# Scores of block 2's attentions from operands split in high and low parts and stacked over 128 partitions

## The chip, the core and the metric

The kernel runs on one NeuronCore of a Trainium2 chip. Five engines work from their own queues: TensorE (PE) multiplies into PSUM, VectorE (DVE) and ScalarE (ACT) work on SBUF and PSUM, GpSimd (POOL) does little here, and SyncE (SP) issues the transfers of the weights. Each engine takes its instructions in the written order; semaphores order the engines among each other. The metric is the time of one execution on the device in microseconds. Less is better.

## What is computed

Two transformer blocks run in a row on 256 tokens of width 1024, in float32. Block 1 has two layers (a gated recurrence and a stick-breaking attention, then a dense feed-forward layer or a mixture of eight experts) and is not touched. Block 2 has two layers. Each projects the tokens and 256 context tokens, runs attentions and projects back. This is what matters here:

```python
def global_gqa(q, k, v, k_ctx, v_ctx):              # layer 0: 8 query heads, 2 key heads, 512 keys
    ...
        sc = jnp.einsum('bqkgd,bnkd->bkgqn', q_blk, k_all).astype(jnp.float32) * scale
        p = jax.nn.softmax(sc, axis=-1).astype(v_all.dtype)
        return jnp.einsum('bkgqn,bnkd->bqkgd', p, v_all)

def context_attention(q_ctx, k_ctx, v_ctx, ...):    # layer 0: the context's own queries, 256 keys

def windowed_gqa(q, k, v, k_ctx, v_ctx, sink_logit):
    ...
        s_loc = jnp.where(m, s_loc, NEG_INF)        # layer 1: 256 keys in a window, 256 context keys, a sink
        p = jax.nn.softmax(jnp.concatenate([s_loc, s_ctx, s_sink], axis=-1), axis=-1)

def neighbourhood_attention(q, k, v, k_ctx, v_ctx, rpb):
    ...                                             # layer 1: 8 heads with keys of their own and a position bias
        p = jax.nn.softmax(jnp.concatenate([s_loc, s_ctx], axis=-1), axis=-1)
```

A head is 64 wide, so a product of scores sums over 64 numbers. Query and key are normed (and most of them rotated) before the scores.

## The kernel before

Values stand transposed: channels on the 128 partitions, tokens along the free dimension. `proj` holds the projections of block 2, 512 columns for 128 channels (256 tokens, then 256 context tokens). Two heads of 64 share a chunk of 128 partitions, and a head's query is its half of the partitions.

The big products run as `mm3`: weights and activations are split in a high part of type fp32r and the rest, and three matmuls of the fp32r kind replace one of float32. ScalarE copies the high part, VectorE subtracts it. The projections of block 2 (`project2`) work so, 13 panels of weights per layer.

The scores don't: in `attend` (the function of that name stands in each engine's part) they are plain float32 matmuls over 64 partitions. `attention_units(layer)` lists 32 units per layer, one for a head and 128 queries. Layer 0's come in fours: two with 512 keys, two (the context's own) with 256. Layer 1's units all have 512 keys: units 0 to 15 are the windowed attention, 16 to 31 the neighbourhood attention. Each score matmul of layer 1 is made in two halves of 256 keys, in two banks.

The units run in a pipeline that each engine's loop writes out by hand:

- TensorE at step i: scores of unit i (it waits until the exponentials of unit i-2 have left the bank), transposes of the probabilities of unit i-2 (four of 128x128, or two; L1079), product with the values of unit i-3.
- VectorE at step i: the mask in layer 1 (L2395, and L2399 copies the sink for the windowed units), the maximum of unit i (L2390 in layer 0, L2402 in layer 1), its negative (L2391, L2403, signalled as `max_ready`), the reciprocal of the sum of unit i-1 (L2409), the scaling of its probabilities (L2410), and the gating of the output of unit i-4 (L2415). Nearly every one waits for the one ahead of it.
- ScalarE at step i: in layer 1 a copy of the context scores, the copy of the transposed probabilities of unit i-2, then the exponentials of unit i, which wait for `max_ready`; in layer 0 the exponentials come ahead of the copy.

L386 is `mm`, the helper of nearly all matmuls, and L1141 is `f`, the helper of all ScalarE's operations.

Between the projections and the units, layer 0 runs `hyena` (a long convolution: eight groups of transposes that ScalarE copies into `yT`, then spectra that VectorE multiplies, with the products of the conditioning panels in between on TensorE). Layer 1's `project2` norms queries and keys on VectorE and ScalarE while TensorE multiplies the next panels.

## Time and profile before

| | us |
|---|---|
| median of 3 runs (2615.28 to 2623.82) | 2621.21 |
| the profiled execution | 2622.54 |
| its span, first to last instruction | 2620.7 |
| units of layer 0, first scores to last gating (2207.83 to 2283.57) | 75.74 |
| units of layer 1, first mask to last gating (2494.14 to 2586.46) | 92.32 |

The profiled execution lasted 1.84 us longer than its span, and 1.33 us longer than the median. The page gives each engine's busy share, and the chain of work that ended last: followed back from the last instruction, at each step to what released it.
### The profile page before, as it was taken

How to read it: one execution, taken by the hardware profiler on the slowest of the kernel's cores; microseconds unless marked ns; L12 is line 12 of the kernel's file. 1: busy time of each engine (PE TensorE's matmuls, PEld its weight loads, DVE VectorE, ACT ScalarE, POOL GpSimd, SP SyncE). 2: the span in 40 equal slices, each digit the busy share in tenths (PEclk: the TensorE clock that was granted, in tenths of full speed). 3: DMA queues.
4: the chain of work that ended last, by engine and by line, in shares of the span. 5: the costliest groups of instructions: out<-in, count | busy, mean ns of one | idle time of the engine just before them, and what ended most of it. 6: DMA issues, size and time to landing. Idle time of an engine off the chain costs nothing.

```text
span 2620.7 us, 34792 instructions
## 1 busy us (share of the span) xinstructions
PE 2455.6 (94%) x13668; PEld 2024.2 (77%) x13681; DVE 1735.7 (66%) x1665; ACT 1317.0 (50%) x1303; POOL 31.7 (1%) x25
## 2 busy tenths in 40 slices
PE   6898999988986999999999999999979998988998
PEld 6898999988985888888888888887448734538967
DVE  5764544467545888888888888886366434616684
ACT  6454434354724767676767777775232201403353
POOL 0100000001000000000000000000000000000000
PEclk9999999989987999999999999999989999999989
DMA  6234455433433989898989999998602222042200
GB/s 238 94 132 145 159 179 180 173 113 113 142 132 115 372 332 375 331 374 331 374 331 366 341 352 352 355 351 334 232 33 81 97 97 96 7 91 81 97 1 17
DMA packets 81633, 531.50 MB, mean 203 GB/s; under 512 B 16919, under 2 KB 17080, under 8 KB 17336
## 3 DMA queue, kind: packets, MB, share of 16 engines
q1 hardware_dynamic: 71856, 523.11, 53.3%
q10 hardware_dynamic: 9672, 6.88, 1.4%
q8 instruction: 80, 1.31, 0.2%
q14 instruction: 25, 0.20, 0.0%
HBM read 528.90 MB, written 1.05 MB: 202 GB/s over the span
## 4 chain that ended last, share of the span: by engine, by line
PE 81%; DVE 10%; ACT 4%; issue 2%; ACTq 1%; DMA 1%; SPq 0%; DVEq 0%
PE ps L386 79%; ACT arena L1141 1%; PE ps L1079 1%; ACTq L1632 1%; ACT B_high L1141 1%; PE ps L804 1%; DVE ring_low L1752 1%; DVE h_parts L2267 1%; DVE arena L1859 1%; DVE arena L1866 1%; ACT L1141 1%; DVE arena L1876 1%; ACT P_high L1141 0%; DVE arena L1851 0%; DMA ring<-panels 0%
## 5 line engine op out<-in xcount | busy, mean ns | idle before, releaser
L2084 DVE TENSOR_TENSOR ring_low<-ring,M_high 128x2048 fp32r<-128x2048 f32 x336 | 760.8, 2290 | 124.8 <-ACT M_high L1141 113.1
L1141 ACT ACTIVATE M_high<-ring 128x2048 fp32r<-128x2048 f32 x336 | 631.2, 1908 | 3.1 <-DMA ring<-panels 3.0
L386 PE MATMUL ps<-M_high,xe_parts 128*128 128x512 f32 x1792 | 600.4, 397 | 2.4 <-DVE xe_parts L2095 2.4
L386 PEld LDWEIGHTS ps<-M_high,xe_parts 128*128 128x128 f32 x1792 | 337.2, 188 | 70.2 <-DVE xe_parts L2095 2.6
L386 PE MATMUL ps<-ring_low,xe_parts 128*128 128x512 f32 x896 | 350.3, 391 | 0.0
L1141 ACT ACTIVATE arena<-ps 128x256 f32<-128x256 f32 (+3 forms) x237 | 115.2, 486 | 299.8 <-PE ps L386 268.0
L386 PE MATMUL ps<-h_parts,B_high 128*128 128x256 f32 x1024 | 193.5, 291 | 21.0 <-DVE ring_low L1752 13.4
L386 PE MATMUL ps<-h_parts,ring_low 128*128 128x256 f32 x704 | 204.3, 290 | 0.0
L386 PEld LDWEIGHTS ps<-ring_low,xe_parts 128*128 128x128 f32 x896 | 169.1, 189 | 32.4
L386 PEld LDWEIGHTS ps<-h_parts,B_high 128*128 128x128 f32 x1024 | 164.9, 198 | 22.8 <-DVE ring_low L1752 14.1
L386 PE MATMUL ps<-M_high,hid_high 128*128 128x512 f32 x448 | 175.9, 393 | 2.1 <-DVE hid_low L2090 2.1
L386 PE MATMUL ps<-M_high,hid_low 128*128 128x512 f32 x448 | 174.4, 389 | 0.0
L386 PE MATMUL ps<-ring_low,hid_high 128*128 128x512 f32 x448 | 174.3, 389 | 0.0
L386 PE MATMUL ps<-y_parts,ring_low 128*128 128x256 f32 (+1 forms) x496 | 167.4, 338 | 0.0
L1956 DVE TENSOR_TENSOR W_low<-ring,W_high 128x2048 fp32r<-128x2048 f32 x42 | 96.2, 2292 | 74.1 <-ACT W_high L1141 74.1
L1752 DVE TENSOR_TENSOR ring_low<-ring,B_high 128x2048 fp32r<-128x2048 f32 x40 | 91.0, 2291 | 76.0 <-ACT B_high L1141 75.5
L386 PEld LDWEIGHTS ps<-h_parts,ring_low 128*128 128x128 f32 x704 | 140.6, 200 | 0.0
L1141 ACT ACTIVATE hid_high<-ps 128x256 fp32r<-128x256 f32 x112 | 43.1, 384 | 178.5 <-PE ps L804 177.8
L386 PE MATMUL ps<-h_high,W_high 128*128 128x256 f32 x448 | 128.5, 287 | 4.0 <-DVE h_low L1730 4.0
L386 PE MATMUL ps<-h_low,W_high 128*128 128x256 f32 x448 | 128.0, 286 | 0.0
L386 PE MATMUL ps<-h_high,W_low 128*128 128x256 f32 x448 | 128.0, 286 | 0.0
L1141 ACT ACTIVATE W_high<-ring 128x2048 fp32r<-128x2048 f32 x42 | 80.1, 1909 | 82.0 <-PE ps L386 82.0
(249 smaller groups left out, 4401.1 us busy)
## 6 DMA issues: line engine op xcount, KB each, us to landing
ring<-panels SPq DMA_DIRECT2D x496, 1024.0 KB, 4.8
arena<-rpb ACTq DMA_DIRECT2D x32, 64.0 KB, 6.4
cst<-consts SPq DMA_DIRECT2D x1, 1760.5 KB, 8.8
xT<-x SPq DMA_DIRECT2D x1, 1024.0 KB, 4.8
cT<-ctx ACTq DMA_DIRECT2D x1, 1024.0 KB, 7.8
arena<-dft ACTq DMA_DIRECT2D x1, 1024.0 KB
y<-xT ACTq DMA_DIRECT2D x1, 1024.0 KB, 3.9
proj<-w ACTq DMA_DIRECT2D x1, 512.0 KB
```

What stands on the lines that cost most here:

```text
L386: return nc.tensor.matmul(o, w, m, start=start, stop=stop, skip_group_check=skip)
L804: last = nc.tensor.transpose(bank(2 + s % 2)[:, k * P:(k + 1) * P], hd[s % 2][:, k * P:(k + 1) * P], K(K_ID))
L1079: last = nc.tensor.transpose(bank(2 + i % 2)[:, c * P:(c + 1) * P], probs(i - 2)[:, c * P:(c + 1) * P], K(K_ID))
L1141: return nc.scalar.activation(o, i, fn, **kw)
L1632: act.dma_start(dst.rearrange("p (a b) -> p a b", a=4), src) \
L1752: V.tensor_tensor(wide_low(q, 0, PW), ring[:, (q % RING) * PW:(q % RING + 1) * PW], proj_high(i).bitcast(F32), ALU.subtract).then_inc(sem( ...
L1859: signal(V.tensor_tensor(v(E[lv % 2]), v(b), v(b)[:, :, B - 1:B].to_broadcast([P, 512 // B, 2 * B]), ALU.subtract), "level_exponent_ready")
L1866: signal(V.tensor_tensor(w(X), w(q), w(E[lv % 2]), ALU.mult), "level_q_ready")
L1876: step(V.reciprocal(lf, lf))
L1956: V.tensor_tensor(split(W_low, p, 0, PW), ring[:, (p % RING) * PW:(p % RING + 1) * PW], split(W_high, p, 0, PW).bitcast(F32), ALU.subtract ...
L2084: V.tensor_tensor(wide_low(q, 0, PW), ring[:, (q % RING) * PW:(q % RING + 1) * PW], moe_high(q, 0, PW).bitcast(F32), ALU.subtract).then_in ...
L2267: V.scalar_tensor_tensor(h_parts[:, k, a], h3[:, k, a], ada(layer, 2 * k + s, 2 * k + s + 1), y_parts[:, k, a].bitcast(F32), ALU.add, ALU. ...
```

## The change

Each product of scores becomes two matmuls of the fp32r kind over 128 partitions. With q = qh + ql and k = kh + kl, high and rest, one operand pair is stacked as [qh; ql] (64 partitions each, in an order that depends on the half) against a key tile of which both halves hold kh, the other the same queries against a tile of which both halves hold kl; their sum is the whole product. In the neighbourhood attention it is the queries that are doubled: [qh; qh] and [ql; ql] against [kh; kl].

The stacked tiles lie over memory that is free by then: `Stacks[0]` over the chunks of the convolution in `proj`, `Stacks[1]` over `hT`, `Window_keys` over `cT`, `Window_queries` over the unused context halves in `proj`. They are made by new helpers: ScalarE copies the high part (`keys_high`, `query_high`, `neighbour_high`), VectorE subtracts for the rest (`keys_low`, `query_low`, `neighbour_low`) after a wait for `scores_high`, and TensorE waits for `scores_split` ahead of the scores.

Where they stand: layer 0's keys and the first two of four query chunks at the start of `hyena`; query chunks 2 and 3 in the pipeline of units, at the end of steps 8 and 16. Layer 1's window keys and queries in `project2`, panels 6 to 11; the eight neighbourhood heads in the pipeline, at the end of steps 2, 5, 8, 11, 19, 21, 23 and 25. For a chunk in layer 0's pipeline that is two copies and two subtractions of 64x512; for a head in layer 1's two of 64x256 and one of 64x512 on either engine.

```diff
+        SPLITS = ([(8, ("q", 2)), (16, ("q", 3))],
+                  [(2, ("n", 0)), (5, ("n", 1)), (8, ("n", 2)), (11, ("n", 3)),
+                   (19, ("n", 4)), (21, ("n", 5)), (23, ("n", 6)), (25, ("n", 7))])
...
-                    q=proj[r, (C_Q + c) * 512 + stream * S + qt * P:][:, 0:P],
-                    k=proj[r, C_K * 512 + stream * S:(C_K + 1) * 512],
+                    scores=lambda a, b: [
+                        (query_tile(layer, c, half)[:, stream * S + qt * P:][:, 0:P],
+                         key_tile(layer, half, low)[:, stream * S + a:stream * S + b]) for low in range(2)],
...
+                        pe.wait_ge(sem("scores_split"), splits_for(layer, i))
+
+                        def score(o, a, b):
+                            (q0, k0), (q1, k1) = u["scores"](a, b)
+                            mm(o, q0, k0, True, False)
+                            return mm(o, q1, k1, False, True)
+
                         if u["kind"] == "plain":
-                            last = mm(bank(i % 2)[:, 0:u["keys"]], u["q"], u["k"], True, True)
+                            last = score(bank(i % 2)[:, 0:u["keys"]], 0, u["keys"])
                         else:
-                            mm(bank(i % 2)[:, 0:S], u["q"], u["k"][:, 0:S], True, True)
-                            last = mm(bank(6 + i % 2)[:, 0:S], u["q"], u["k"][:, S:512], True, True)
+                            score(bank(i % 2)[:, 0:S], 0, S)
+                            last = score(bank(6 + i % 2)[:, 0:S], S, 512)
...
+                    if layer and p == 6:
+                        act.wait_ge(sem("window_turned"), 1)
+                        keys_high(1)
+                    elif layer and 7 <= p < 11:
+                        query_high(1, p - 7)
...
+            def query_high(layer, c):
+                n = S if layer else 512
+                for half in range(2):
+                    r = half_rows(half)
+                    ins = f(query_tile(layer, c, half)[r, 0:n], proj[r, (C_Q + c) * 512:(C_Q + c) * 512 + n], ACT.Copy)
+                ins.then_inc(sem("scores_high"), 1)
+
+            def neighbour_high(h):
+                high, _, key = neighbour_tiles(h)
+                r, c = half_rows(h % 2), h // 2
+                for to in range(2):
+                    f(high[half_rows(to), :], proj[r, (C_NQ + c) * 512:(C_NQ + c) * 512 + S], ACT.Copy)
+                f(key[r, :], proj[r, (C_NK + c) * 512:(C_NK + c + 1) * 512], ACT.Copy) \
+                    .then_inc(sem("scores_high"), 1)
...
+                    for at, (kind, c) in SPLITS[layer]:
+                        if at == i and kind == "q":
+                            act.wait_ge(sem("scores_ready"), 8 * (c - 1))
+                            query_high(0, c)
+                        elif at == i:
+                            if c >= 4:
+                                act.wait_ge(sem("scores_ready"), n + 16 + 2 * (c - 3))
+                            neighbour_high(c)
...
+            def query_low(layer, c):
+                n = S if layer else 512
+                dve.wait_ge(sem("scores_high"), nth(dve, "scores_high"))
+                for half in range(2):
+                    r = half_rows(half)
+                    ins = V.tensor_tensor(query_tile(layer, c, half)[half_rows(1 - half), 0:n],
+                                          proj[r, (C_Q + c) * 512:(C_Q + c) * 512 + n],
+                                          query_tile(layer, c, half)[r, 0:n].bitcast(F32), ALU.subtract)
+                ins.then_inc(sem("scores_split"), 1)
+
+            def neighbour_low(h):
+                high, low, key = neighbour_tiles(h)
+                r, c = half_rows(h % 2), h // 2
+                dve.wait_ge(sem("scores_high"), nth(dve, "scores_high"))
+                for to in range(2):
+                    V.tensor_tensor(low[half_rows(to), :], proj[r, (C_NQ + c) * 512:(C_NQ + c) * 512 + S],
+                                    high[r, :].bitcast(F32), ALU.subtract)
+                V.tensor_tensor(key[half_rows(1 - h % 2), :], proj[r, (C_NK + c) * 512:(C_NK + c + 1) * 512],
+                                key[r, :].bitcast(F32), ALU.subtract).then_inc(sem("scores_split"), 1)
...
             def hyena():
                 dve.wait_ge(sem("natural_copied"), nth(dve, "natural_copied", 8))
+                keys_low(0)
+                query_low(0, 0)
+                query_low(0, 1)
...
+                    for at, (kind, c) in SPLITS[layer]:
+                        if at == i and kind == "q":
+                            query_low(0, c)
+                        elif at == i:
+                            neighbour_low(c)
                 announce("y2_ready")
```

On VectorE, in the windowed units of layer 1, one step follows the other like this before (gating, then mask, sink, maximum and its negative of the next unit, reciprocal, scaling):

```order
L2415 TENSOR_TENSOR yT<-ps,proj 64x128
L2395 SCALAR_TENSOR_TENSOR arena<-ps,cst 128x256
L2399 COPY arena<-sml 128x1
L2402 TENSOR_REDUCE stat<-arena 128x1
L2403 TENSOR_SCALAR stat<-stat 128x1
```

At the end of step 8 of the changed kernel three subtractions stand between the gating and the next mask (`Stacks_67` is `Stacks[1]`):

```order
L2540 TENSOR_TENSOR yT<-ps,proj 64x128
L2460 TENSOR_TENSOR Stacks_67<-proj,Stacks_67 64x256 x2
L2462 TENSOR_TENSOR Stacks_67<-proj,Stacks_67 64x512
L2520 SCALAR_TENSOR_TENSOR arena<-ps,cst 128x256
L2524 COPY arena<-sml 128x1
L2527 TENSOR_REDUCE stat<-arena 128x1
L2528 TENSOR_SCALAR stat<-stat 128x1
```

Nothing else moved on VectorE there. On ScalarE the copies stand behind the exponentials of the same step, here with the semaphores that an instruction waits for (first before, where the exponentials are followed by the next unit's copy of context scores, then after):

```order
L1141 ACTIVATE arena<-ps 128x512 [waits o_ready,probs_turned]
L1141 ACTIVATE arena,stat<-arena,stat 128x513 [waits max_ready]
L1141 ACTIVATE arena<-ps 128x256 [waits probs_scaled_exp,scores_ready]
```

```order
L1189 ACTIVATE arena<-ps 128x512 [waits o_ready,probs_turned]
L1189 ACTIVATE arena,stat<-arena,stat 128x513 [waits max_ready]
L1189 ACTIVATE Stacks_67<-proj 64x256 x2
L1189 ACTIVATE Stacks_67<-proj 64x512
L1189 ACTIVATE arena<-ps 128x256 [waits probs_scaled_exp,scores_ready]
```

The three copies moved in between, and have no wait of their own. On TensorE, in the middle of layer 0's units, a score matmul (512 or 256 keys) becomes two, between unchanged values and transposes:

```order
L386 MATMUL ps<-arena,proj 64x128 x4
L386 MATMUL ps<-proj 128x512
L1079 MATMUL ps<-cst,arena 128x128 x2
L386 MATMUL ps<-arena,proj 64x128 x2
L386 MATMUL ps<-proj 128x256
```

```order
L427 MATMUL ps<-arena,proj 64x128 x4
L427 MATMUL ps<-Stacks_66 128x512 x2
L1127 MATMUL ps<-cst,arena 128x128 x2
L427 MATMUL ps<-arena,proj 64x128 x2
L427 MATMUL ps<-Stacks_66 128x256 x2
```

The order of the rest is the same. POOL and SP have the same rows.

## Rows read from the trace of the kernel before

**Rows 1.** Windows over both stages: length, busy by engine, granted clock, DMA.

```profile
2207.83:2283.57 75.74, 71.07 (x353) 41.35 (x352) 50.41 (x159) 38.14 (x100) 0.00 (x0) 0.95 0.05 20
2494.14:2586.46 92.32, 89.18 (x504) 64.53 (x504) 72.70 (x208) 56.97 (x127) 0.00 (x0) 0.91 0.00 1
```

**Rows 2.** Timeline, TensorE, layer 0: start, length, what [idle before, releaser].

```profile
2237.02 1.12 PE L386 MATMUL ps<-proj 64*128 64x512 f32 x2
2238.07 0.44 PE L1079 MATMUL ps<-cst,arena 128*128 128x128 f32 x2
...
2242.34 0.66 PE L1079 MATMUL ps<-cst,arena 128*128 128x128 f32 x4 [0.19 <-DVE arena L2410]
...
2243.51 0.70 PE L386 MATMUL ps<-proj 64*128 64x256 f32 x2
...
2245.74 0.69 PE L386 MATMUL ps<-proj 64*128 64x512 f32 x1
```

**Rows 3.** Timeline, VectorE and ScalarE, one windowed unit of layer 1.

```profile
2532.19 0.42 DVE L2395 SCALAR_TENSOR_TENSOR arena<-ps,cst 128x256 f32<-128x256 f32 x1
...
2533.74 0.72 ACT L1141 ACTIVATE arena<-arena,stat 128x513 f32<-128x513 f32 x1 [0.44 <-DVE stat L2403]
...
2534.47 0.28 DVE L2415 TENSOR_TENSOR yT<-ps,proj 64x128 f32<-64x128 f32 x1
...
2534.85 0.43 DVE L2395 SCALAR_TENSOR_TENSOR arena<-ps,cst 128x256 f32<-128x256 f32 x1
```

**Rows 4.** Timeline, VectorE, one neighbourhood unit of layer 1.

```profile
2577.43 0.42 DVE L2395 SCALAR_TENSOR_TENSOR arena<-ps,arena 128x256 f32<-128x256 f32 x1 [0.29 <-PE ps L386]
...
2579.52 0.29 DVE L2415 TENSOR_TENSOR yT<-ps,proj 64x128 f32<-64x128 f32 x1
```

**Rows 5.** Timeline, TensorE, layer 1's projections: two fp32r matmuls in a stream.

```profile
2442.85 0.28 PE L386 MATMUL ps<-ring_low,y_parts 128*128 128x256 f32 x1
2442.97 0.28 PE L386 MATMUL ps<-N_high_odd,h_parts 128*128 128x256 f32 x1
```

**Rows 6.** Groups by form, block 2, ScalarE and VectorE: busy us, mean ns.

```profile
L1141 ACT ACTIVATE arena<-proj 128x256 f32<-128x256 f32 x8 | 3.1, 419 | 0.0
L1141 ACT ACTIVATE arena<-proj 128x512 f32<-128x512 f32 x5 | 3.1, 638 | 0.0
...
L2357 DVE TENSOR_TENSOR hT<-hT,arena 128x512 f32<-128x512 f32 x8 | 5.5, 692 | 0.3
```

**Rows 7.** Timeline, VectorE, layer 1's norms: two instructions without a wait.

```profile
2363.00 0.48 DVE L2279 SCALAR_TENSOR_TENSOR hT<-xT,ada_a,rstd 128x256 f32<-128x256 f32 x1
2363.40 0.48 DVE L2267 SCALAR_TENSOR_TENSOR h_parts<-hT,ada,y_parts 128x256 fp32r<-128x256 f32 x1
```

**Rows 8.** Timeline, VectorE: start of the spectra, and a panel late in layer 1.

```profile
2111.23 0.69 DVE L2355 TENSOR_TENSOR hT<-ps,arena 128x512 f32<-128x512 f32 x1 [32.81 <-PE ps L386]
...
2467.26 2.29 DVE L2322 TENSOR_TENSOR ring_low<-ring,N_high_even 128x2048 fp32r<-128x2048 f32 x1 [2.71 <-ACT N_high_even L1141]
```

**Rows 9.** Timeline, TensorE, layer 0: the longest pause among its first units.

```profile
2213.17 1.22 PE L386 MATMUL ps<-proj 64*128 64x256 f32 x2 [3.36 <-ACT arena L1141]
```

**Rows 10.** A window of 2 us behind it, TensorE: length, busy, granted clock, DMA.

```profile
2218.00:2220.00 2.00, 2.00 (x9) 0.57 0.00 0
```

**Rows 11.** Windows of 2 us, all engines, around two shorter pauses of TensorE.

```profile
2118.00:2120.00 2.00, 0.12 (x1) 0.00 (x0) 1.84 (x3) 0.00 (x0) 0.00 (x0) 1.00 0.85 270
...
2122.00:2124.00 2.00, 2.00 (x4) 0.91 (x3) 0.00 (x0) 0.00 (x0) 0.00 (x0) 0.50 0.19 78
...
2142.00:2144.00 2.00, 0.71 (x4) 0.09 (x1) 1.90 (x4) 0.00 (x0) 0.00 (x0) 1.00 1.08 369
2144.00:2146.00 2.00, 1.38 (x3) 0.68 (x4) 0.51 (x1) 0.00 (x0) 0.00 (x0) 1.00 0.82 270
```

**Rows 12.** Timeline, TensorE, one unit of layer 1 at the lower clock.

```profile
2504.56 2.07 PE L386 MATMUL ps<-proj 64*128 64x256 f32 x4
...
2509.50 0.85 PE L386 MATMUL ps<-proj 64*128 64x256 f32 x2
```

More of the change, by code:

```diff
@@ L276, in qk_chunks, with half_rows, key_tile, query_tile @@
                     + [(C_NQ + c, S, 4, False) for c in range(4)] + [(C_NK + c, 512, 5, False) for c in range(4)])
+        Stacks = (over("Stacks_0", at_proj, C_HU * 512, 4096), over("Stacks_1", at_hT, 0, 4096))
+        Window_keys = over("Window_keys", at_cT, 0, 2048)
+        Window_queries = over("Window_queries", at_proj, 0, 10 * 512)
+        def half_rows(half):
+            return slice(half * 64, half * 64 + 64)
+        def key_tile(layer, half, low):
+            t = Window_keys if layer else Stacks[0]
+            return t[:, half * 1024 + low * 512:half * 1024 + low * 512 + 512]
+        def query_tile(layer, c, half):
+            if layer:
+                at = (c + 6 * half) * 512 + S
+                return Window_queries[:, at:at + S]
+            at = 2048 + (c % 2) * 1024 + half * 512
+            return Stacks[0][:, at:at + 512]
+        def neighbour_tiles(h):
+            at = (h % 4) * 1024
+            return Stacks[1][:, at:at + S], Stacks[1][:, at + S:at + 512], Stacks[1][:, at + 512:at + 1024]
+        SPLITS = ([(8, ("q", 2)), (16, ("q", 3))],
+                  [(2, ("n", 0)), (5, ("n", 1)), (8, ("n", 2)), (11, ("n", 3)),
+                   (19, ("n", 4)), (21, ("n", 5)), (23, ("n", 6)), (25, ("n", 7))])
+        def splits_for(layer, i):
+            if layer == 0:
+                return 1 + (i // 8 + 1)
+            if i < 16:
+                return 5 + 1 + (i // 4 + 1)
+            return 5 + 5 + ((i - 16) // 2 + 1)
         def attention_units(layer):
@@ L299, in neighbour @@
                     half=half, keys=512, kind="neighbour",
-                    q=proj[r, (C_NQ + c) * 512 + qt * P:][:, 0:P], k=proj[r, (C_NK + c) * 512:(C_NK + c + 1) * 512],
+                    scores=lambda a, b: [(neighbour_tiles(h)[low][:, qt * P:(qt + 1) * P], neighbour_tiles(h)[2][:, a:b])
+                                         for low in range(2)],
                     v=lambda n: proj[:, (C_NV + 2 * (h // 4)) * 512 + n * S + (h % 4) * 64:][:, 0:64],
@@ L2295, in project2 @@
                             qk_norm(chunks, i)
+                    if layer and p == 5:
+                        announce("window_turned")
+                    elif layer and p == 7:
+                        keys_low(1)
+                    elif layer and 8 <= p < 12:
+                        query_low(1, p - 8)
                     if layer == 0 and 5 <= p < 11:
```

18 lines of the change are left out of this document (added).

## The prediction

> **What bounds the kernel now.** I read the windows over the two stages of units first. Layer 0's last 75.74 us, with TensorE busy for 71.07, VectorE for 50.41 and ScalarE for 38.14; layer 1's last 92.32 us, with 89.18, 72.70 and 56.97 [rows 1]. By these shares TensorE bounds both, and its scores are what shrinks. The timelines tell more. In layer 0 four units take TensorE from 2237.02 to 2245.74, that is 8.72 us, and TensorE hardly pauses; the one wait is 0.19 us for VectorE's scaling [rows 2]. In layer 1 a windowed unit takes 2.66 us, and so long does VectorE: its chain runs from the mask at 2532.19 to the end of the gating at 2534.75, 2.56 us, and with the step of some 0.04 to the next instruction that is 2.60 [rows 3]. "Busy" hides this, because the steps between instructions that wait for each other are not counted. Only in the neighbourhood units does VectorE pause, 0.29 us a unit: 2577.43 to 2579.81 is 2.38, with the step 2.42 [rows 4]. So layer 1 has two engines at the bound, and the change relieves one and loads the other.
>
> **What the matmuls give.** No row shows the new pair, so I bound it. Matmuls of the fp32r kind in a stream start 0.12 us apart at 256 columns [rows 5]. Twice that is the least for 256 keys, 0.24; four times, 0.48, for 512 keys and for a unit of layer 1. The most is today's price: 1.05 for 512 keys in layer 0 (2237.02 to 2238.07), and 0.70 less the overlap of 0.07 that the 512 record shows (1.12 against 1.05) for 256, 0.63 [rows 2]. The first matmul behind a wait has nothing that covers its head: in the stream a record is 0.28 long at a distance of 0.12, so some 0.16 come on top [rows 5], and I take 0.2, an estimate, for the second weight load. So 0.65 and 0.44, nearer to the stream than to today's, because the operands are of the stream's kind.
>
> The Trainium skill ("TensorE: Matmul & The Clock Gate", Part 3: Packing small matmuls) says that weight loads overlap running matmuls only where the row groups differ. The stacked operands always use all rows, so by it every second weight load would stand bare. The trace speaks against it: full-row matmuls that each bring weights start 0.12 us apart [rows 5]. By it layer 0 would give about half of its gain, and the sum would be 3 to 4 us higher.
>
> Layer 0, four units: 2 x (1.05 - 0.65) + 2 x (0.63 - 0.44) = 1.2 us less on TensorE. The wait of 0.19 grows, since VectorE's maximum and scaling don't get faster: by the 0.19 that the 256-key scores in front of it give up. About 1.0 remains. The stage has eight such groups; the first runs in another order behind the longest pause [rows 9], so I count seven: **-7 us**, between -8.3 and -1 for the bounds.
>
> Layer 1: TensorE's unit falls from 2.66 by some 0.4, but VectorE's 2.60 and 2.42 stand. 16 x 0.06 + 16 x 0.24 = 4.8: **-5 us**. The price of the matmul hardly matters here; at today's price it is 0.
>
> **What the splits cost outside the pipelines.** At the start of the convolution ScalarE makes eight copies and VectorE eight subtractions of 64x512. VectorE is idle for 32.81 us until 2111.23 [rows 8], and 8 x 0.64 + 8 x 0.69 = 10.6 us even in a row [rows 6] fit between the last natural copy, some 14 us ahead, and that. In layer 1's projections four subtractions of 512 (2.8 us) come into a pause of 2.71 [rows 8], and ScalarE has longer ones. A tenth may show on VectorE; TensorE has the next panel's parts by then. **0**; if the cover went, 2 us.
>
> **What they cost inside.** Here is the main term. A head of layer 1 is split at the end of a step. VectorE waits there for ScalarE's copies. These stand behind the exponentials of the same step, and those behind the maximum that VectorE itself has just delivered. So the wait is a round trip. From `max_ready`: exponentials 0.72 (2533.74, at once) [rows 3]; two copies of 256 and one of 512, 0.42 and 0.64 alone [rows 6], 1.3 with the overlap that instructions without waits show (two of 0.48 start 0.40 apart) [rows 7]; semaphores about 0.1. Together 2.1. VectorE's own work up to there is reciprocal, scaling and gating: from 2533.74 to 2534.75, 1.01 [rows 3]. It waits 1.1, then subtracts: two of 0.42 (mask, 256 columns) [rows 3] and one of 0.69 [rows 6] with the overlap, 1.4. That is 2.5 us on the engine that bounds the stage, and the next mask, maximum, exponentials and transposes queue behind. Only 64 partitions take part, but the gating of 64x128 takes 0.28 [rows 3], which fits the columns; I take no discount. Eight heads: **+20 us**. The bounds: with the wait covered 8 x 1.4 = 11, with no overlap and 0.3 more on ScalarE 24.
>
> The Trainium skill ("VectorE: DVE Perf Modes", Two Vector instructions with no wait between them) says that VectorE holds an instruction until all earlier ones have finished when its output starts in another quadrant than the last. The subtractions write one half, then the other. The trace shows the overlap only where all start alike [rows 7]. By it a split would cost 0.1 to 0.2 more, and the sum would be 1 to 2 us higher.
>
> In layer 0 two chunks are split likewise: ScalarE's exponentials 0.69, the copy of transposed probabilities that stands ahead of the split there (some 0.4), two copies of 512 (1.2), 0.15 for semaphores: 2.4, against some 0.9 of VectorE's. Wait 1.5, subtractions 1.35, less the 0.2 that VectorE had to spare: 2.65. Twice: **+5 us**, between 2.5 and 7.
>
> **What the pauses do to the clock.** While VectorE is held, TensorE gets through the scores and values that are ready, then stands still for about 3 us, ten times. A pause of 3.36 us [rows 9] was followed by the lower clock until about 2219.7 (a mean of 0.57 from 2218 to 2220), 6.5 us [rows 10]. Of two shorter ones, 1.88 and at least 1.29 us (busy for 0.12 and 0.71 of 2), the first was followed by the lower clock for 2 us at least, the second was not [rows 11]. At the lower clock a unit of layer 1 took 4.94 us, 2.00 of them scores [rows 12]; with new scores at 1.3 it would be 4.2, against VectorE's 2.6: each microsecond there loses up to 0.4, and 0 while VectorE is the late one. Ten stays of 2 us: 8; of 6.5 us: 26; none: 0. I take **+8**, nearer to the short ones, because VectorE's wait covers part of it.
>
> **Sum.** -7 - 5 + 0 + 20 + 5 + 8 = +21. The profiled execution's 2622.54 becomes 2643.5; the median was 1.3 lower, so 2642.
>
> **The rivals.**
>
> *VectorE's wait is covered, and the subtractions too.* If the copies were done by the time VectorE comes, and the subtractions fell into its pauses, -12 remains: 2609, faster. For it: busy shares of 50 in 76 and 73 in 92 [rows 1]. Against it: VectorE's chain of 2.60 in 2.66 [rows 3] has no such pauses, and the copies cannot start ahead of the exponentials. It decides at a wait of 0 and 8 x 1.4 us of slack. 0.05.
>
> *Only the wait is covered.* 8 x 1.4 + 2 x 1.35 - 12 = +2, without pauses long enough for the clock: 2623, no change (within 0.3%, about 7.9 us, which is what a measurement of this kernel can tell from none). It needs VectorE to come 1.1 us later than the rows say. 0.10.
>
> *The lower clock stays for most of both stages.* With 26 in place of 8: 2660. For it the pause of 3.36 and the stay of 6.5 behind it [rows 9, 10], and that the new pauses come every two to three units. The Trainium skill ("TensorE: Matmul & The Clock Gate", HAM oscillation) has a rule that pauses of TensorE bring the clock down again and again; the rows agree for the long one. Against it: at the lower clock TensorE pauses less. 0.20.
>
> *The pair is no cheaper than the one matmul*, since the moving operand or its weights stall. Then the -12 fall away: 2654. Against it the stream [rows 5]. 0.05.
>
> **Chances.** Forecast 0.60, at 2642, its own range 2632 to 2653: splits and clock together are +33, and between two thirds and 1.3 times of that, less 12, they give +10 to +31. Faster is the first rival, 0.05. The same: the second, and 0.02 of the forecast's lower edge, 0.12. Slower by over 0.3%: 0.83. The range reaches to the clock rival and leaves out the first two: 2629 to 2661.
>
> **What would show it.** Layer 1's stage near 110 us instead of 92.32; eight stretches in which VectorE waits about 1.1 us for ScalarE's copies and then subtracts for 1.4, with TensorE idle for about 3 us; layer 0 about even; windowed units without a split at 2.6 us, bound by VectorE. I would be wrong if VectorE went into the subtractions without a wait, if it turned out to have slack between the units, or if the groups of layer 0 without a split still took 8.7 us.

## The result and the profile after

| | before | after |
|---|---|---|
| median of 6 runs, us | 2616.80 (2608.41 to 2623.82) | 2633.41 (2628.40 to 2647.70) |
| the profiled execution, us | 2622.54 | 2633.55 |
| layer 0's units, first scores to last gating, us | 75.74 | 76.80 |
| layer 1's units, first mask to last gating, us | 92.32 | 110.68 |

The changed kernel takes 1.0073 of the time before, with a 95% interval of 1.0053 to 1.0094, that is 14 to 25 us more. Forecast were 21 us more, 2642 us, from 2629 to 2661. The last gating of layer 0 began at 2283.67 in the kernel before, so by the measure of the kernel after its 75.74 us are 75.84.

The windows over the two stages, in answer to [rows 1] (length, then busy time of TensorE, its weight loads, VectorE, ScalarE and GpSimd, granted clock, DMA):

```profile
2205.22:2282.02 76.80, 63.50 (x353) 45.56 (x352) 53.13 (x163) 40.56 (x105) 0.00 (x0) 0.89 0.05 20
2487.16:2597.84 110.68, 84.48 (x504) 66.82 (x504) 84.54 (x231) 64.57 (x151) 0.00 (x0) 0.85 0.00 1
```

TensorE has 4.7 us less to do in layer 1 (89.18 before), although more of the stage runs at the lower clock, and the stage is 18.4 us longer. VectorE has 11.8 us more (72.70 before). The rest of the 18.4 is VectorE waiting, and the granted clock is 0.85 after 0.91.

One split in layer 1, on ScalarE and VectorE, and TensorE's pause behind it (timeline: start, length, what, in brackets the idle time ahead and who ended it), in answer to [rows 3]:

```profile
2503.39 0.73 ACT L1189 ACTIVATE arena<-arena,stat 128x513 f32<-128x513 f32 x1 [0.56 <-DVE stat L2528]
...
2504.02 0.19 ACT L1189 ACTIVATION_READ_ACCUMULATOR arena<-arena,stat 128x1 f32 x1
2504.11 0.28 DVE L2540 TENSOR_TENSOR yT<-ps,proj 64x128 f32<-64x128 f32 x1
...
2504.23 1.36 ACT L1189 ACTIVATE Stacks<-proj 64x256 fp32r<-64x256 f32 x3
...
2505.69 0.86 DVE L2460 TENSOR_TENSOR Stacks<-proj,Stacks 64x256 fp32r<-64x256 f32 x2 [1.30 <-ACT Stacks L1189]
2505.73 0.54 PEld L427 LDWEIGHTS ps<-Window_keys,Window_queries 128*128 128x128 f32 x4 [0.17 <-issue]
2505.73 0.74 PE L427 MATMUL ps<-Window_keys,Window_queries 128*128 128x256 f32 x4
2506.56 0.69 DVE L2462 TENSOR_TENSOR Stacks<-proj,Stacks 64x512 fp32r<-64x512 f32 x1
2507.28 0.43 DVE L2520 SCALAR_TENSOR_TENSOR arena<-ps,cst 128x256 f32<-128x256 f32 x1
...
2509.57 1.11 PE L1127 MATMUL ps<-cst,arena 128*128 128x128 f32 x4 [3.10 <-DVE arena L2535]
```

From the end of the gating, 2504.39, VectorE waits 1.30 us for the third copy, then subtracts until the next mask at 2507.28, 1.59 us. TensorE finishes the next scores at 2506.47 and stands still for 3.10 us. The matmuls behind the pause run at half speed: four transposes took 0.66 us at full clock, here 1.11. Over all splits, the summary by tile for the stacks (who waited for it: us, times):

```profile
who waited for it (us, times):
...
  DVE Stacks L2460: 10.7, 8
  DVE Stacks L2450: 2.8, 2
```

TensorE in layer 0, in a group of four units without a split, in answer to [rows 2]:

```profile
2260.22 0.66 PE L1127 MATMUL ps<-cst,arena 128*128 128x128 f32 x4 [0.45 <-DVE arena L2535]
...
2261.39 0.50 PE L427 MATMUL ps<-Stacks 128*128 128x256 f32 x2
2261.90 0.66 PE L1127 MATMUL ps<-cst,arena 128*128 128x128 f32 x4
...
2263.51 0.73 PE L427 MATMUL ps<-Stacks 128*128 128x512 f32 x2
2264.08 0.38 PE L1127 MATMUL ps<-cst,arena 128*128 128x128 f32 x2
...
2267.90 0.66 PE L1127 MATMUL ps<-cst,arena 128*128 128x128 f32 x4 [0.46 <-DVE arena L2535]
```

The pair costs 0.57 us for 512 keys and 0.51 for 256, and the wait for VectorE's scaling, once in the group, has grown from 0.19 to 0.46. The group takes 7.68 us (8.72 before).

Outside the two stages the profiled spans of this study differ by up to 16 us with nearly the same work. One reason is that a stay at the lower clock falls into some of them and not into others, as here in the projections of layer 1, before and after:

```profile
2380.00:2390.00 10.00, 9.30 (x32) 7.38 (x32) 5.21 (x4) 2.64 (x5) 0.00 (x0) 0.66 0.07 29
```

```profile
2380.00:2390.00 10.00, 10.00 (x81) 9.57 (x80) 1.57 (x2) 0.00 (x0) 0.00 (x0) 1.00 0.01 2
```

So the two profiled executions lie only 11 us apart, and the medians 17. Below, the stages are compared, and the medians of several runs. A stage's length is taken there on VectorE alone, from the start of its first maximum (layer 0) or mask (layer 1) to the start of its last gating, in the one profiled execution of each kernel; how long a stay at the lower clock lasts differs between such executions, as the end of this document shows. Each ratio compares with runs of the kernel before that were made together with that kernel's, so it differs a little from the ratio of the medians in the table.

| kernel | layer 0, us | layer 1, us | median, us | ratio to before (95%) |
|---|---|---|---|---|
| before | 74.6 | 92.3 | 2616.8 | |
| after | 76.0 | 110.7 | 2633.4 | 1.0073 (1.0053 to 1.0094) |
| 1 subtractions a step later | 68.7 | 103.9 | 2622.8 | 1.0023 (1.0008 to 1.0038) |
| 2 no splits inside | 65.8 | 84.9 | 2597.8 | 0.9915 (0.9892 to 0.9939) |
| 3 splits, plain scores | 97.1 | 115.3 | 2657.4 | 1.0144 (1.0118 to 1.0170) |
| 4 pauses filled | 71.5 | 105.9 | 2625.3 | 1.0028 (1.0013 to 1.0043) |
| 5 splits on GpSimd | 66.2 | 86.9 | 2600.3 | 0.9929 (0.9905 to 0.9954) |
| 6 copies spread | 71.5 | 99.3 | 2617.3 | 1.0000 (0.9984 to 1.0016) |
| 7 spread, subtractions on GpSimd | 67.9 | 88.3 | 2604.7 | 0.9942 (0.9919 to 0.9964) |
| 8 as 3, pauses filled | 80.7 | 109.1 | 2635.9 | 1.0076 (1.0048 to 1.0103) |
| 9 as 2, one matmul of the pair | 64.3 | 84.7 | 2596.4 | 0.9919 (0.9897 to 0.9942) |

### The profile page after: what moved, and what is told of

The parts are those of the page before. It is cut to its first block, busy times and chain, and to the rows that moved or that the text cites. A ratio compares the mean times of both kernels' runs of the same rounds, so it can differ in the third digit from the quotient of the medians.

```text
span 2631.7 us, 34962 instructions
## 1 busy us (share of the span) xinstructions
PE 2442.3 (93%) x13681; PEld 2029.4 (77%) x13681; DVE 1761.5 (67%) x1713; ACT 1338.3 (51%) x1351; POOL 31.7 (1%) x25
## 4 chain that ended last, share of the span: by engine, by line
PE 78%; DVE 12%; ACT 5%; issue 2%; ACTq 1%; DMA 1%; DVEq 0%; SPq 0%
PE ps L427 76%; ACT arena L1189 1%; ACTq L1718 1%; ACT B_high L1189 1%; PE ps L845 1%; PE ps L1127 1%; DVE stat L2527 1%; DVE h_parts L2353 1%; DVE arena L1952 1%; DVE ring_low L1838 1%; DVE arena L1945 1%; ACT L1189 1%; DVE arena L1962 0%; DVE arena L2535 0%; ACT Stacks L1189 0%
```

## The experiments

The theory: the pairs give 12 us or more, and the ten splits inside the pipelines take it back, by VectorE's wait, by its subtractions and by the lower clock behind TensorE's pauses. The rivals: the loss sits elsewhere (the splits ahead of the pipelines), the wait costs nothing by itself, or the clock costs nothing because VectorE is the late one.

**2. Without the splits inside.** On VectorE and ScalarE the loops over `SPLITS` in `attend` are gone; TensorE waits only for the splits that are left, and the units whose stacks are no longer made read stacks of the same shape from other chunks. VectorE's part of the edit:

```diff
-                    for at, (kind, c) in SPLITS[layer]:
-                        if at == i and kind == "q":
-                            query_low(0, c)
-                        elif at == i:
-                            neighbour_low(c)
...
```

> The changed kernel without the ten splits inside the pipelines: the copies and subtractions of query chunks 2 and 3 and of the eight neighbourhood heads are left out, those units read the stacks of other chunks of the same shape, and the rest is as in the changed kernel. It shows the price of the splits with all that hangs on them, and what the matmuls alone give. If the splits inside cost what the profile of the changed kernel says (8 x 2.8 and 2 x 4.85 us, and some 4 to 5 us of lower clock behind layer 1's), it is 33 to 37 us faster than the changed kernel and 13 to 17 us faster than before, ratio to before 0.994. If the pair gives nothing, it equals the kernel before, ratio 1.000; if the loss came from the splits ahead of the pipelines or from the new operands' place, it stays near 1.005.

Measured: 35.6 us faster than the changed kernel, as expected, and 19 faster than before (ratio 0.9915), a little over the 13 to 17. So the loss is inside the pipelines, and the copies and subtractions ahead of them cost nothing that shows. The pairs give 8.8 us in layer 0 and 7.4 in layer 1.

**9. One matmul of the pair.** On top of 2:

```diff
...
-                            mm(o, q0, k0, True, False)
-                            return mm(o, q1, k1, False, True)
+                            return mm(o, q0, k0, True, True)
...
```

> The run without the splits inside the pipelines, with only the first matmul of each pair: the product with the low parts of the keys is left out as well. It shows whether the scores still bound a stage. If VectorE bounds layer 1, its stage stays at 84.9 us, within 0.5 but for the first units at the lower clock, although TensorE has half of the scores' work less. In layer 0 VectorE's own chain for four units is about 7.1 us (maximum, negative, reciprocal, scaling and gating with the steps between them: 2 x 1.98 and 2 x 1.58) against 7.69 measured: 8 x 0.5 = 4 us less, 62 us. So 2594 us, ratio to before 0.990. Rival, TensorE still bounds both: 0.25 us a unit less in layer 1 too, 8 us, and 2 x 0.24 + 2 x 0.12 for four units in layer 0, 6 us: 2584.

Measured: layer 1 stays where it was (84.7 against 84.9 us), so its units have VectorE as their bound, as [rows 3] had it. In layer 0 a group takes 7.38 us instead of 7.69, some half of the 0.59 that was expected: VectorE now waits once in a group for the scores of 512 keys.

```profile
2246.05 0.69 DVE L2505 TENSOR_REDUCE stat<-ps 128x1 f32<-128x512 f32 x1 [0.37 <-PE ps L426]
```

The first group, at the lower clock, took 0.4 us more, and the median (2596.4 against 2597.8) doesn't tell the two kernels apart.

**4. Pauses filled.** Idle matmuls behind each split, ahead of the transposes at which TensorE stood still:

```diff
+                        if any(at == i - 2 for at, _ in SPLITS[layer]):
+                            for _ in range(18):
+                                mm(bank(2 + i % 2)[:, 0:S], key_tile(layer, 0, 0)[:, 0:P], key_tile(layer, 0, 0)[:, 0:S],
+                                   True, True)
                         pe.wait_ge(sem("probs_ready"), nth(pe, "probs_ready"))
```

> The changed kernel with 18 idle matmuls of 256 columns (fp32r, into the bank that the next transposes overwrite) ahead of the transposes in front of which TensorE stands still behind each split: at 0.12 us apart they take some 2.2 of the 3.1 us. Nothing that VectorE or ScalarE does is touched. It shows what the lower clock behind the pauses costs. If the steps above 2.6 and 2.4 us that follow splits in layer 1 (3.97, 3.56, 3.98, 3.00, 3.50: 5 us together) and the part of layer 0's 4.85 us per split that wait and subtractions don't explain (2 x 2.2) are the clock's, it is 9 us faster than the changed kernel, between 5 and 12, with a granted clock of 1.00 in both stages but for their first units. Rival, the clock costs nothing because VectorE bounds the stage: 0, or 1 to 3 us slower where the idle matmuls are in the way.

Measured: 8.1 us faster by the medians, 9.3 in the two stages. The windows over both pipelines without their ends, first with the pauses filled, then the changed kernel:

```profile
2215.00:2275.00 60.00, 55.45 (x352) 40.36 (x351) 47.90 (x147) 32.10 (x89) 0.00 (x0) 1.00 0.00 1
2495.00:2580.00 85.00, 76.51 (x547) 62.26 (x546) 69.83 (x189) 53.32 (x127) 0.00 (x0) 1.00 0.00 1
```

```profile
2215.00:2275.00 60.00, 51.71 (x289) 36.94 (x287) 43.39 (x132) 28.75 (x80) 0.00 (x0) 0.89 0.00 1
2495.00:2580.00 85.00, 63.80 (x380) 50.49 (x380) 65.80 (x179) 49.97 (x117) 0.00 (x0) 0.86 0.00 1
```

With nothing taken from VectorE or ScalarE the granted clock is 1.00 throughout, and the stages lose 4.5 and 4.8 us. So the clock has a price of its own beside VectorE's.

**1. The subtractions a step later.** The copies are long done when VectorE comes:

```diff
-                        if at == i and kind == "q":
+                        if at + 1 == i and kind == "q":
                             query_low(0, c)
-                        elif at == i:
+                        elif at + 1 == i:
                             neighbour_low(c)
```

> The changed kernel with the subtractions of each split inside the pipelines moved one step later on VectorE; ScalarE's copies stay where they are, so that they are long done when VectorE comes. In the profile of the changed kernel VectorE waited 1.3 us for the copies at each of eight heads and 1.4 us at each of two query chunks. Theory A, the wait goes: 8 x 1.3 + 2 x 1.4 = 13 us less than the changed kernel, and 3 to 5 more by shorter pauses of TensorE, ratio to it 0.994. Theory B, the wait only moves in layer 1: ScalarE's copies end at 2505.59, its copy of the context scores comes behind them and ends near 2506.05, while VectorE without the split would stand at the maximum at 2505.05; it waits 1.0 us there instead of 1.3, so 8 x 0.3 = 2.4 us less. In layer 0 the maximum reads PSUM itself and needs no copy, so the 2 x 1.4 go under either theory. B gives -5 us, between 0 and -8, ratio to the changed kernel 0.998. I hold B likelier.

Measured: 10.6 us faster than the changed kernel, between the two theories. The timeline of a split in layer 1, on ScalarE and VectorE:

```profile
2499.45 1.47 ACT L1189 ACTIVATE Stacks<-proj 64x256 fp32r<-64x256 f32 x3
2499.77 0.42 DVE L2520 SCALAR_TENSOR_TENSOR arena<-ps,cst 128x256 f32<-128x256 f32 x1
...
2500.83 0.84 ACT L1189 ACTIVATE arena<-ps 128x256 f32<-128x256 f32 x2
...
2501.29 0.69 DVE L2527 TENSOR_REDUCE stat<-arena 128x1 f32<-128x513 f32 x1 [0.91 <-ACT arena L1189]
...
2503.24 0.85 DVE L2460 TENSOR_TENSOR Stacks<-proj,Stacks 64x256 fp32r<-64x256 f32 x2
```

B is right on the wait: it has moved to the maximum, which needs the copy of context scores that now stands behind ScalarE's three copies (0.91 us here, 0.91 to 1.32 and 1.13 on the mean over the eight heads, instead of 1.34). What B missed is the clock: layer 1 is 6.8 us shorter, of which the waits give some 2, and experiment 4 had 4.8 for the clock. TensorE's pause comes in two parts, here 1.13 us ahead of the transposes at 2502.94 and 1.74 at 2507.02, and of the 14 pauses of 1.02 to 1.85 us in layer 1 one was followed by the lower clock. Layer 0 is 7.3 us shorter, with 1.45 us left of each split, which is the two subtractions.

**6. The copies spread.** ScalarE's copies for a head go one by one into its gaps, VectorE's subtractions stay a step later:

```diff
...
+                            head_copies(i, 0)
                             if i >= 2:
                                 turned_copy(i - 2)
+                            head_copies(i, 1)
+                            head_copies(i, 2)
                             act.wait_ge(sem("max_ready"), nth(act, "max_ready"))
...
```

> The changed kernel with ScalarE's copies for the eight heads put singly into the gaps that ScalarE has inside a unit (0.35 us ahead of the copy of the transposed probabilities, 0.57 us ahead of the exponentials), over two steps for a head, and with all subtractions inside the pipelines a step later on VectorE. VectorE then waits neither for the copies nor, at the maximum, for a copy of context scores that stands behind them. What is left is the subtractions: 8 x 1.5 + 2 x 1.4 = 15 us over the run without the splits, and 1 to 2 us of lower clock: 2598 + 16 = 2614, ratio to before 0.998 to 0.999. Rival: ScalarE's gaps are too small (0.4 and 0.64 us into 0.35 and 0.57, less in the neighbourhood units), the exponentials come later and VectorE waits 0.2 to 0.4 us a head: 2617, ratio 1.000.

Measured: 2617.3 us, the rival's number, but hardly by its reason. The exponentials came late by some 0.1 us a head (0.55 at the first, among the opening units), not by 0.2 to 0.4. A split among the windowed units costs 4.08 to 4.19 instead of 2.60 us from mask to mask, its subtractions and next to nothing else, here head 1's:

```profile
2506.97 0.42 DVE L2535 SCALAR_TENSOR_TENSOR arena<-ps,cst 128x256 f32<-128x256 f32 x1
...
2509.57 0.86 DVE L2475 TENSOR_TENSOR Stacks<-proj,Stacks 64x256 fp32r<-64x256 f32 x2
2510.44 0.69 DVE L2477 TENSOR_TENSOR Stacks<-proj,Stacks 64x512 fp32r<-64x512 f32 x1
2511.16 0.43 DVE L2535 SCALAR_TENSOR_TENSOR arena<-ps,cst 128x256 f32<-128x256 f32 x1
```

The profiled execution is a long one (2621.8 us); its stages are 20 us over those of experiment 2, where the subtractions were to give 15. Most of the rest follows stays at the lower clock: 0.5 to 0.8 us behind each of three splits in layer 1, and in layer 0 behind both splits (the group took 10.25 and 10.46 us, against 9.10 in experiment 1 with the same instructions there). With the wait taken away, the gain of the pairs and the price of the subtractions cancel.

**5. The splits on GpSimd.** Copies and subtractions both, with one wait between them:

```diff
...
+                    for o, x in copies:
+                        pool.tensor_copy(o, x).then_inc(sem("pool_steps"), 1)
+                        nth(pool, "pool_steps")
+                    pool.wait_ge(sem("pool_steps"), seen[(pool.engine, "pool_steps")])
+                    for o, x, h in subs:
+                        ins = pool.tensor_tensor(o, x, h.bitcast(F32), ALU.subtract)
+                    ins.then_inc(sem("scores_split"), 1)
...
```

> The changed kernel with the ten splits inside the pipelines, copies and subtractions both, moved to GpSimd, which is idle in block 2; VectorE and ScalarE run the units as if nothing were split. Before, GpSimd took 1.27 to 1.53 us for a product of 128x512, so a head (two copies of 256 and one of 512, the same in subtractions) should take some 5 us there, and it has two to three steps of 2.4 to 2.6 us for it. Theory C, the loss came from VectorE and ScalarE alone: the time is that of the run without the splits, 2598 us, ratio to before 0.992. Theory D, the two engines hinder each other: VectorE's scaling reads and writes SBUF, and each that meets an instruction of GpSimd waits for part of it, 8 heads x 2 units x some 0.6 us = 10 us, ratio 0.995 to 0.996. In the trace, D would show VectorE's scaling (0.49 us) or its neighbours longer where GpSimd works. I take D's direction with less: ratio 0.994.

Measured: 2600.3 us, 0.9929 of the time before, faster than both kernels; the 2.5 us to experiment 2 are within the two intervals. A head took 1.4 us of copies and 2.9 of subtractions there. Groups of VectorE's scaling by form, block 2, first the changed kernel, then this one (count, busy us, mean ns):

```profile
L2535 DVE TENSOR_SCALAR arena<-arena,stat 128x512 f32<-128x512 f32 x48 | 23.3, 486 | 1.8
```

```profile
L2552 DVE TENSOR_SCALAR arena<-arena,stat 128x512 f32<-128x512 f32 x48 | 25.8, 537 | 1.7
```

Masks, maxima and gatings kept their means; the scalings became longer, those of 512 columns by 2.5 us in all. So the hindrance of theory D is there, at a quarter of its 10 us.

**7. Spread copies, subtractions on GpSimd.** ScalarE's side as in 6, GpSimd's `tensor_tensor` as in 5.

> As the run with ScalarE's copies spread over its gaps, but with the subtractions inside the pipelines on GpSimd instead of VectorE. A head is then some 2.6 us on GpSimd (two of 256, one of 512 columns), half of what it has when the copies are made there too. If VectorE and GpSimd don't hinder each other, 2598 to 2601 us, ratio to before 0.992 to 0.993. If they do, half of the loss of the run with everything on GpSimd, so that this one is the faster of the two.

Measured: 2604.7 us; its interval overlaps that of 5, and it isn't the faster one. Half the work on GpSimd did not mean half the hindrance:

```profile
2499.07 1.60 POOL L1793 TENSOR_TENSOR Stacks<-proj,Stacks 64x256 fp32r<-64x256 f32 x2 [5.76 <-ACT Stacks L1189]
2499.10 0.98 DVE L2573 TENSOR_SCALAR arena<-arena,stat 128x512 f32<-128x512 f32 x1
...
2500.45 0.42 DVE L2558 SCALAR_TENSOR_TENSOR arena<-ps,cst 128x256 f32<-128x256 f32 x1
```

Here GpSimd starts when ScalarE's copies end, and that is just when VectorE's scaling comes: nine scalings took 0.84 to 1.53 us instead of 0.49. In 5 the start hung on TensorE's scores, and seven of 512 columns were hit, by 0.1 to 0.55 us.

**3 and 8. Plain scores with all splits.** In 3 the stacks are made and not read; 8 has the idle matmuls of 4 as well.

```diff
...
-                            (q0, k0), (q1, k1) = u["scores"](a, b)
-                            mm(o, q0, k0, True, False)
-                            return mm(o, q1, k1, False, True)
+                            return mm(o, u["q"], u["k"][:, a:b], True, True)
...
```

> The changed kernel with all its splits and waits, but scores by one float32 matmul over 64 partitions as before; the stacked tiles are made and not read. It shows what the pair is worth beside the splits. If the pair gives what layer 0's units without a split show (8.72 to 7.69 us for four), the plain scores cost 6 to 8 us there again, 1 to 5 in layer 1, where VectorE bounds and its pauses let TensorE catch up, and some more where the clock is low: 9 us slower than the changed kernel, between 6 and 16, ratio to before 1.011. Rival, the pair is no cheaper: 0.

> The run with the plain float32 scores and all splits, with the 18 idle matmuls of the run with filled pauses behind each split. With plain scores layer 0 lost 21 us more than with the pairs, and its groups of four units show why: two groups in a row at 14 us behind each split, where 8.72 is the time at the full clock; in layer 1 it lost 5. Theory: the pause brings the lower clock, and at the lower clock the float32 scores keep TensorE so late that the stay lasts for two groups. Then the filled pauses give back most of it: layer 0 falls from 97 to 83 us or less (8 groups at 8.7, two splits of 2.8, the first group's 3), and the whole is 17 us faster than with plain scores, between 12 and 22: 2640 us, ratio to before 1.008. Rival: the plain scores themselves collide with the splits (TensorE can't catch up after the pause), then the idle matmuls give no more than the 8 us that they gave beside the pairs: 2649.

Measured: 3 is 24 us slower than the changed kernel, far over the 6 to 16, and layer 0 is 21 us longer. Its groups of four units took 12.09, 14.61, 13.71, 8.72, 13.98, 14.70 and 8.71 us. The second stands ahead of the first split, behind the pause of 3.36 us that opens the stage (so the expectation of 8 was wrong to put it behind a split), the third behind the first split, the fifth and sixth behind the second. The windows behind the second split's pause, which ended at 2264.52:

```profile
2265.00:2269.00 4.00, 4.00 (x16) 2.59 (x15) 2.75 (x10) 2.11 (x6) 0.00 (x0) 0.55 0.00 0
2269.00:2273.00 4.00, 4.00 (x12) 1.84 (x11) 0.75 (x2) 0.00 (x0) 0.00 (x0) 0.50 0.00 0
2273.00:2277.00 4.00, 4.00 (x12) 2.00 (x10) 1.16 (x5) 1.05 (x3) 0.00 (x0) 0.50 0.00 0
2277.00:2281.00 4.00, 4.00 (x15) 2.52 (x14) 2.83 (x10) 1.86 (x6) 0.00 (x0) 0.50 0.00 0
2281.00:2285.00 4.00, 4.00 (x16) 2.69 (x15) 1.57 (x6) 1.29 (x4) 0.00 (x0) 0.50 0.00 0
```

TensorE is busy for all of it and yet stays at the lower clock for some 20 us. With the pairs the stays behind the splits in layer 0 were over within 8 us. With the pauses filled (experiment 8) layer 0 falls by 16.4 us to 80.7, and the median by 21.5. But 4.8 of the 16.4 are the second group's, 9.85 after 14.61 us, and no pause was filled ahead of it; its stay behind the opening pause was shorter, for a reason that isn't known. The windows over the opening units, first experiment 3, then 8:

```profile
2210.00:2230.00 20.00, 16.70 (x49) 9.35 (x50) 8.57 (x27) 8.81 (x22) 0.00 (x0) 0.60 0.11 44
```

```profile
2210.00:2230.00 20.00, 19.81 (x79) 11.17 (x78) 10.60 (x34) 7.96 (x24) 0.00 (x0) 0.75 0.00 1
```

The groups behind the splits give the other 11.8 (10.91, 10.92 and 8.72 after 13.71, 13.98 and 14.70), and these are the clock's: it is 1.00 from 2230 to 2270 in experiment 8, behind the filled pauses. Beside experiment 4, which has the same pauses filled, the plain scores cost 9.2 us in layer 0, in line with the 8.8 of experiment 2, and 3.2 in layer 1.

## Why the prediction held, step by step

- **What bounds.** Layer 1 with VectorE at its bound was right: windowed units without a split take 2.60 us and neighbourhood units 2.41 from mask to mask, the 2.60 and 2.42 that the chain gave, and half of the scores' work less changes nothing (experiment 9).
- **Layer 0's scores, -7.** The pair was taken at 0.65 and 0.44 us and measured at 0.57 and 0.51, together 2.16 for a group against 2.18; the group gains 1.03 for 1.0. The stage gains 8.8 (experiment 2), more than the bound of 8.3, because the first group, which was left out of the count, gains 2.0 as well. A pause of 4.1 us stands in it (3.36 before), and part of the group runs at the lower clock, where scores take longer. The rule of the Trainium skill ("TensorE: Matmul & The Clock Gate", Part 3: Packing small matmuls) that weight loads overlap running matmuls only where the row groups differ is not borne out: two matmuls that use all rows and bring their own weights cost 0.57 us for 512 keys, and in the pair at 2263.51 the second load began 0.11 us behind the start of the first matmul and ended 0.04 us ahead of the second one's.
- **Layer 1's scores, -5.** The units at the full clock gave some 4.1, near the 4.8. Another 3.3 came from units 1 to 4, which ran for the most part at the lower clock in both kernels: 15.2 us from mask to mask before, 11.95 in experiment 2. The term was sized on the full clock alone. How much of the 3.3 is the pairs' is open: the stay there lasted 17 us in the profiled execution before and 10 in experiment 2, but 10 also with the plain scores of experiments 3 and 8.
- **Splits outside, 0.** Right: nothing is left in experiment 2. ScalarE's eight copies took 5.12 us and VectorE's eight subtractions 5.60, ended 5.31 us ahead of the spectra that VectorE waits for anyway.
- **Splits in layer 1, +20.** Experiment 4 against 2, both at the full clock but for the first units: 105.9 - 84.9 = 21.0. The wait was 1.34 on the mean for 1.1, mainly because the copies began 0.84 us behind the start of the exponentials and not 0.72: ScalarE's read-out of their sum (0.19 in the timeline above) lies between, which the count left out. The subtractions took 1.5 to 1.6 for 1.4, so that seven splits made their step 2.7 to 2.85 us longer, not 2.5. The first made up for it: it fell into the opening units at the lower clock, where VectorE waits for TensorE anyway, and cost 1.5.
- **Splits in layer 0, +5.** 71.5 - 65.8 = 5.7.
- **The clock, +8.** 4.5 in layer 0 and 4.8 in layer 1 (changed kernel against experiment 4). Of eight pauses of 2.79 to 3.19 us seven were followed by the lower clock, for 3 to 7 us from its fall; those of 1.27 and 1.56 were not. The mechanism came as forecast, but the number is in part luck. The +8 were ten stays of 2 us at a loss of 0.4 us in each; the granted clock of 0.89 over 60 us and 0.86 over 85 us, against 1.00 with the pauses filled, makes some 37 us at the lower clock, and 9.3 us lost in them are 0.25 for each. Stays longer than taken and a loss smaller than taken cancelled. The rival with 26 did not come. With plain scores (experiment 3) a stay of some 20 us followed a split in layer 0, and filling the pauses gave back 11.8 us there.
- **The sum.** -8.8 - 7.4 + 0 + 21.0 + 5.7 + 9.3 = +19.8 in the two stages, where +21 was forecast; the medians differ by 17, and the ratio of 1.0073 makes +19. The terms are steps from one kernel's stages to the next, so they must add up to the difference of the two kernels; what they test is each term. The gains came out at -16.2 for the -12 of the forecast, the costs at +36.0 for +33: both were sized too small, and the two errors nearly cancel, which is luck. That the time came out at 2633 and not 2642 is for about half the kernel before, whose median over six runs is 2616.8 instead of 2621.2.
- **The rivals.** A covered wait (experiments 1 and 6) comes out near no change, 2617 to 2623, as the second rival said, and the subtractions alone are then what eats the gain. Wait and subtractions both covered come out faster, 2600 (experiment 5), where the first rival had 2609; but VectorE had no room for that, it took another engine.

One hold of VectorE was weighed by the Trainium skill ("VectorE: DVE Perf Modes", Two Vector instructions with no wait between them): an instruction waits for all earlier ones when its output starts in another quadrant than the last. The changed kernel shows it. In heads with an odd number all three outputs alternate between the halves, and the split of head 1 above lasts 1.59 us. In even ones the last two start alike, and head 0 takes 1.49:

```profile
2495.47 0.85 DVE L2460 TENSOR_TENSOR Stacks<-proj,Stacks 64x256 fp32r<-64x256 f32 x2 [1.71 <-ACT Stacks L1189]
2496.25 0.68 DVE L2462 TENSOR_TENSOR Stacks<-proj,Stacks 64x512 fp32r<-64x512 f32 x1
2496.96 0.42 DVE L2520 SCALAR_TENSOR_TENSOR arena<-ps,cst 128x256 f32<-128x256 f32 x1
```

The third starts 0.78 us after the first instead of 0.87: a hold costs 0.1. With one hold between the three in even heads and two in odd ones that is 0.1 to 0.2 for a split, as was given, and it is part of what made the subtractions 1.5 to 1.6 instead of 1.4.

**What stays open:** which pauses bring the clock down. One of 2.81 us did not; two of 1.34 us in layer 0 did in experiment 6 (0.79 and 0.67 in the 4 us around them) and didn't in experiment 1 with the same instructions. In the kernel before, two pauses of nearly the same length already differed: one of 1.90 us (ended at 2120.02) was followed by the lower clock, one of 1.91 (ended at 2144.62) was not; the prediction read the second, from a window, as at least 1.29. And how long a stay lasts: 20 us with TensorE busy throughout in experiment 3, under 8 behind the splits with the pairs.

## What to carry to other kernels

Before an engine's work is made cheaper, add up the chain of the next engine with the steps between its instructions: here it stood at 2.60 of 2.66 us while its busy share was 79%, and there was no room on it for the preparation of the cheaper operands. A wait for a helper engine that gets its own input from the waiting one costs the round trip less what the waiting engine does meanwhile (2.30 - 1.00 = 1.30 us here). Moving the waiting instruction later took the wait away in layer 0, but in layer 1 it moved it to the next instruction that stands behind the helper's work. Taking the work to an idle engine (2600 us, 0.9929) is what kept the gain. And a pause of some 3 us on TensorE had a second price in seven cases of eight, the lower clock behind it, which idle matmuls show and give back.

## What the runs showed of the hardware

- **GpSimd and VectorE.** A scaling by VectorE (SBUF to SBUF, 128x512) that began 0.03 us behind a subtraction of 64x256 on GpSimd took 0.98 us instead of 0.49; up to 1.53 behind one of 512. The mask (one operand in PSUM) and the maximum kept 0.42 and 0.69 us. The Trainium skill ("SBUF — State Buffer", Who interferes with whom) says that GpSimd and certain VectorE instructions, scalings among them, share a pair of ports which the first holds for its whole instruction. The trace agrees for the subtractions. For GpSimd's copies it agrees in part only. In experiment 5 a scaling began within the first of three copies, 0.25 us before that copy's end by the profile, and took 0.54 us, so it was hardly held. At another place of that run (2495.78) a copy of 64x256 began within a scaling, and it took 0.63 us instead of 0.39. The timeline of the first place, GpSimd and VectorE:

```profile
2477.98 1.60 POOL L1773 CAST Stacks<-proj 64x256 fp32r<-64x256 f32 x3 [239.95 <-PE ps L427]
2478.12 0.54 DVE L2552 TENSOR_SCALAR arena<-arena,stat 128x512 f32<-128x512 f32 x1
```

- **Half the partitions.** Subtractions over 64 partitions cost as much as over 128: 5.60 us for eight of 64x512, 0.70 each, against 0.69 [rows 6].
- **Stays at the lower clock.** The pause ahead doesn't set their length: the opening pause of 3.36 us, with the same float32 scores behind it before and in experiment 3, was followed by 6.5 us at the lower clock in one profile and by 21 in the other (2213.5 to 2234.6), with TensorE hardly idle in either. In experiment 8, again with these scores, it was 10.2. In the seven kernels that take whole pairs this stay was 3.4 us each time, behind a pause of 4.1.
